# An expert layer on one core: the tokens become the stationary operand, the weights stream in three rounded passes

**Trace summary.** The page is one execution under the profiler, slowest core; times in us unless marked ns, Lnnn a source line. Parts: engine busy times, 40 slices in busy tenths (PEclk is TensorE's granted clock), DMA queues, the critical chain, the costliest instruction groups (busy, mean ns, idle before and its releaser), DMA issues. The chain is left out here.

```text
span 2384.9 us, 33937 instructions
## 1 busy us (share of the span) xinstructions
PE 2177.9 (91%) x14162; PEld 1923.8 (81%) x14162; DVE 909.8 (38%) x1730; ACT 666.9 (28%) x1198; POOL 179.8 (8%) x258
## 2 busy tenths in 40 slices
PE   5995997999999999689995799999999999999998
PEld 5995873555677778578884799999999999999586
DVE  4202653444277596544657111111111111111365
ACT  3311213555243443444331111111111111111465
POOL 0112110000000000010000000001100000000000
PEclk9997997999999999899997899999999999999999
DMA  3212310111312322643222777777776777677221
GB/s 133 107 65 86 111 68 22 23 23 23 116 52 98 99 71 71 205 148 113 101 88 109 267 260 252 261 246 251 252 251 237 256 261 250 232 252 241 57 84 67
DMA packets 195827, 352.22 MB, mean 148 GB/s; under 512 B 21440, under 2 KB 72768, under 8 KB 194272
## 3 DMA queue, kind: packets, MB, share of 16 engines
q1 hardware_dynamic: 177296, 286.24, 35.2%
q0 software_dynamic: 18384, 63.84, 8.2%
HBM read 295.57 MB, written 54.44 MB: 147 GB/s over the span
## 5 line engine op out<-in xcount | busy, mean ns | idle before, releaser
L2076 PE MATMUL ps<-e_x,e_raw 128*128 128x160 f32 x4096 | 561.0, 300 | 0.0
L2076 PEld LDWEIGHTS ps<-e_x,e_raw 128*128 128x128 f32 x4096 | 558.7, 191 | 0.4
L2076 PE MATMUL ps<-e_h,e_raw 128*128 128x160 f32 x2048 | 296.7, 299 | 0.0
L2076 PEld LDWEIGHTS ps<-e_h,e_raw 128*128 128x128 f32 x2048 | 281.6, 190 | 0.9
L2181 ACT ACTIVATE aff_hidden<-ps 128x160 f32<-128x160 f32 x128 | 38.8, 303 | 495.7 <-PE ps L2076 495.7
L2201 DVE TENSOR_TENSOR aff_hidden<-ps,aff_hidden 128x160 f32<-128x160 f32 x128 | 41.5, 324 | 288.7 <-ACT aff_hidden L2181 288.7
L158 PE MATMUL ps<-act_hi,w_hi 128*128 128x512 f32 (+1 forms) x384 | 144.6, 377 | 6.1 <-DVE w_lo L308 4.3
L868 PE MATMUL ps<-a_p,v_ones 128*128 128x512 f32 (+1 forms) x288 | 140.3, 569 | 0.0
L159 PE MATMUL ps<-act_lo,w_hi 128*128 128x512 f32 (+1 forms) x384 | 138.8, 362 | 0.0
L160 PE MATMUL ps<-act_hi,w_lo 128*128 128x512 f32 (+1 forms) x384 | 138.5, 361 | 0.0
L2209 DVE TENSOR_SCALAR e_y_s<-ps,gate_s 128x256 f32<-128x256 f32 x64 | 30.9, 483 | 272.5 <-PE ps L2126 272.5
(11 more groups left out here) (294 smaller groups left out, 3731.1 us busy)
## 6 DMA issues: line engine op xcount, KB each, us to landing
e_raw<-in_w_gate_e SPq DMA_DIRECT2D x32, 2048.0 KB, 7.9
e_raw<-in_w_up_e SPq DMA_DIRECT2D x32, 2048.0 KB, 11.8
e_raw<-in_w_down_e SPq DMA_DIRECT2D x32, 2048.0 KB, 8.3
w_raw<-in_w_blk SPq DMA_DIRECT2D x10, 1024.0 KB, 4.9
w_raw<-fm_scratch SPq DMA_DIRECT2D x80, 128.0 KB, 2.4
w_raw<-in_w_blk SPq DMA_DIRECT2D x16, 512.0 KB, 5.2
fm_scratch<-gate_out POOLq DMA_DIRECT2D x32, 256.0 KB, 2.3
tm_scratch<-m_x POOLq DMA_DIRECT2D x50, 128.0 KB, 2.0
```

The lines of the kernel that those rows point to most:

```text
L2076: last = pe.matmul(ps[:, bank, 0:CAP], raw[slot][:, k, cols], src[:, k, :], start=(k == 0), stop=(k == KT - 1))
```

**Timings so far.**

| | before |
|---|---|
| time, median of three | 2385.9 us |
| span of the profiled execution | 2384.9 us |
| its own time among the three | not singled out; the three lie within 2385.85 and 2388.51 us |
| TensorE busy | 2177.9 us, 91% |
| VectorE busy | 909.8 us, 38% |
| ScalarE busy | 666.9 us, 28% |
| gate and up products, L2076, e_x | 4096 records, 561.0 us |
| down products, L2076, e_h | 2048 records, 296.7 us |
| loads of expert weights | 96 of 2 MB |
| DMA rate in the experts (slices 23 to 36 of 40) | about 250 GB/s |

**Task.**

```python
def expert_choice_ffn(h, w_router, w_gate, w_up, w_down):
    ...
    aff = jax.nn.softmax((tok @ w_router).astype(jnp.float32), axis=-1)
    C = EC_CAPACITY * N // N_EXPERTS                 # 128 (sample), 32 (prompt)
    gate, idx = lax.top_k(aff.T, C)
    xe = tok[idx]
    hid = jax.nn.silu(jnp.einsum("ecd,edf->ecf", xe, w_gate)) * jnp.einsum("ecd,edf->ecf", xe, w_up)
    ye = jnp.einsum("ecf,efd->ecd", hid, w_down) * gate[..., None].astype(tok.dtype)   # d = f = 1024
    out = jnp.zeros_like(tok).at[idx.reshape(-1)].add(ye.reshape(-1, D))
```

**Patch.** For the 128 sample tokens, the tokens (and later the hidden) are the stationary operand and 512 columns of weights stream. Each operand is split into a rounded high part (ScalarE) and the rest (VectorE), and each product is taken as three passes in the rounded type: high by high, high by low, low by high. Each block is split in two units of four 128-row pieces; a ring of four units of high and low parts stands between the splitting and TensorE. For the 32 prompt tokens the products stay in plain fp32, from the unsplit block, with the tokens as a 32-column stationary operand: four such matmuls stand side by side in four column tiles of TensorE, each with another 128 (gate, up) or 256 (down) columns of weights, and gate and up are done for each block right behind the sample's units of that block. The hidden is turned on TensorE instead of the result. The prompt's rows are added as quarters of rows. The per-layer weights of the next stage go through the same ring.

```diff
+            def unit(e, u):
+                b, n = u // 2, (u // 2) % 2
+                bank = (G_BANK, U_BANK, Y_BANK)[b // 2] + n
+                src = (xh, xl) if b < 4 else (hth, htl)
+                hi, lo = ring.halves(e * UNITS + u)
+                pe.wait_ge(S["lo"], e * UNITS + u + 1)
...
+                ks = range(KT)[ring.ks(u)]
+                for k in ks:
+                    last = split3(pe, ps[:, bank, :], [a[:, k, :] for a in src], (hi[:, k, :], lo[:, k, :]), k == 0, k == KT - 1)
+                last.then_inc(S["unit"], 1)
+
+            def prompt(e, slots, src, done):
                 for k in range(KT):
+                    for j in range(GROUP):
+                        at = (j % 2) * QW
+                        last = pe.matmul(ps[j * CAP_P:(j + 1) * CAP_P, P_BANK, 0:QW], src(k), raw[slots[j // 2]][:, k, at:at + QW],
+                                         start=(k == 0), stop=(k == KT - 1), skip_group_check=True)
+                last.then_inc(S[done], 1)
+
+            def gate_or_up(e, b, done):
+                at, n = group(e)[1] * CAP_P, b % 2
+                for k in range(KT):
+                    for j in range(GROUP):
+                        last = pe.matmul(ps[j * CAP_P:(j + 1) * CAP_P, P_BANK, n * P:(n + 1) * P], xp[:, k, at:at + CAP_P],
+                                         raw[b][:, k, j * P:(j + 1) * P], start=(k == 0), stop=(k == KT - 1), skip_group_check=True)
+                last.then_inc(S[done], 1)
...
+            for e in range(E):
+                for u in (0, 1):
+                    unit(e, u)
+                if e:
+                    pe.wait_ge(S["y_p"], e)
+                gate_or_up(e, 0, "pg")
+                for u in (2, 3):
+                    unit(e, u)
+                gate_or_up(e, 1, "pg")
+                for u in (4, 5):
+                    unit(e, u)
+                pe.wait_ge(S["gated_p"], e + 1)
+                gate_or_up(e, 2, "pu")
+                for u in (6, 7):
+                    unit(e, u)
+                turn_hidden(e, 0)
+                gate_or_up(e, 3, "pu")
+                turn_hidden(e, 1)
+                for u in (8, 9):
+                    unit(e, u)
+                turn_hidden_prompt(e)
+                for u in (10, 11):
+                    unit(e, u)
+                if e + 1 < E:
+                    if group(e + 1)[1] == 0:
+                        turn_group(group(e + 1)[0])
+                    turn(e + 1)
+                pe.wait_ge(S["hpt"], e + 1)
+                prompt(e, (4, 5), lambda k: hpt[:, k // GROUP, (k % GROUP) * CAP_P:(k % GROUP + 1) * CAP_P], "pd")
...
         @block.scalar
...
+            def high(w):
+                hi, _ = ring.halves(w)
+                ks, b = ring.ks(w), (w // ring.UNITS) % BLOCKS
+                act.wait_ge(loaded[b], 16 * (w // UNITS) + 16)
+                if w >= AHEAD:
+                    act.wait_ge(S["unit"], w - AHEAD + 1)
+                act.activation(hi[:, ks, :], raw[b][:, ks, :], ACT.Copy).then_inc(S["hi"], 1)
...
         @block.vector
...
+            def low(w):
+                hi, lo = ring.halves(w)
+                ks, b = ring.ks(w), (w // ring.UNITS) % BLOCKS
+                dve.wait_ge(S["hi"], w + 1)
+                dve.tensor_tensor(lo[:, ks, :], raw[b][:, ks, :], hi[:, ks, :].bitcast(F32), ALU.subtract).then_inc(S["lo"], 1)
...
             top.rest(dve)
...
+            for w in range(AHEAD):
+                low(w)
+            turn(0)
```

More of the change, by code:

```diff
@@ L65 @@
 LEVELS = (32, 16, 8, 4, 2, 1)
+WE = 512
 class Chain:
@@ L1816, in place_results @@
         self.posf = sb("t_posf", [E, CAP])
-        self.idx = (sb("idx_s", [CAP_S, E], U32), sb("idx_p", [CAP_P, E], U32))
-        self.gate = (sb("gate_s", [CAP_S, E]), sb("gate_p", [CAP_P, E]))
+        self.idx_s, self.idx_quarters = sb("idx_s", [CAP_S, E], U32), sb("idx_quarters", [P, E], U32)
+        self.gate_s, self.gate_quarters = sb("gate_s", [CAP_S, E]), sb("gate_quarters", [P, E])
         self.idx_group = sb("idx_group", [P, E // GROUP], U32)
@@ L1848, in rest @@
         dve.tensor_copy(self.idx_group[:, :], ps[:, 4, 0:E // GROUP])
[L1849 to L1853, removed]
+        dve.tensor_copy(self.idx_s[:, :], ps[:, 0, 0:E]).then_inc(self.done, 1)
+        for j in range(GROUP):
+            part = slice(j * CAP_P, (j + 1) * CAP_P)
+            dve.tensor_scalar(self.idx_quarters[part, :], ps[part, 1, 0:E], float(GROUP), float(j), ALU.mult, ALU.add)
+        dve.tensor_copy(self.gate_s[:, :], ps[:, 2, 0:E])
+        dve.tensor_copy(self.gate_quarters[:, :], ps[:, 3, 0:E]).then_inc(self.done, 1)
+        dve.wait_ge(self.done, 2)
     def tensor(self, pe):
@@ L1861, in tensor, with __init__, place, ks @@
                       start=True, stop=True, skip_group_check=True)
-        pe.transpose(ps[0:CAP_P, 1, 0:E], self.posf[:, CAP_S:CAP], i16)
         pe.transpose(ps[:, 2, 0:E], self.val[:, 0:CAP_S], i16)
-        pe.transpose(ps[0:CAP_P, 3, 0:E], self.val[:, CAP_S:CAP], i16).then_inc(self.tr_done, 1)
+        for j in range(GROUP):
+            part = slice(j * CAP_P, (j + 1) * CAP_P)
+            pe.matmul(ps[part, 1, 0:E], self.posf[:, CAP_S:CAP], i16, start=True, stop=True, skip_group_check=True)
+            last = pe.matmul(ps[part, 3, 0:E], self.val[:, CAP_S:CAP], i16, start=True, stop=True, skip_group_check=True)
+        last.then_inc(self.tr_done, 1)
+class ExpertRing:
+    UNITS = 2
+    SLOTS = 2
+    def __init__(self, core, mem):
+        sb = lambda name, shape, dt=F32: mem.enter_context(core.nc.sbuf_tensor(name, shape, dt))
+        self.hi, self.lo = (sb("e_" + half, [P, self.SLOTS, KT, WE], F32R) for half in ("hi", "lo"))
+        self.mid = [sb("e_raw2", [P, KT, WE]), sb("e_raw3", [P, KT, WE])]
+        self.pair = sb("e_raw4", [P, 2, KT, WE])
+    def place(self, core, mem):
+        sb = lambda name: mem.enter_context(core.nc.sbuf_tensor(name, [P, KT, WE], F32))
+        self.raw = [sb("e_raw0"), sb("e_raw1")] + self.mid + [self.pair[:, 0], self.pair[:, 1]]
+    def ks(self, u):
+        return slice((u % self.UNITS) * KT // self.UNITS, (u % self.UNITS + 1) * KT // self.UNITS)
+    def halves(self, u):
+        b = u // self.UNITS
+        return self.hi[:, b % self.SLOTS], self.lo[:, b % self.SLOTS]
 class PleProduct:
     EARLY = 5
-    def __init__(self, core, mem):
-        sb = lambda name, shape: mem.enter_context(core.nc.sbuf_tensor(name, shape, F32))
+    def __init__(self, core, ring):
         self.core = core
[L1879 to L1882, removed]
+        flat = [b[:, :, :].rearrange("p k c -> p (k c)") for b in ring.mid]
         self.kt = PLE // P
@@ L1886, in __init__ @@
         self.tail = flat[1][:, self.kt * D:(self.kt + 2) * D]
-        self.body = self.pair[:, :, :, :].rearrange("p a k c -> p (a k c)")
+        self.body = ring.pair[:, :, :, :].rearrange("p a k c -> p (a k c)")
         self.loaded, self.made, self.read = core.kept_sems("l_product", 3)
@@ L1919, in keep, with stage_experts @@
                            ).then_inc(self.read, 1)
-def stage_experts(core, top, spare, x_place, w_ahead, ahead, w_mem):
+def stage_experts(core, top, spare, x_place, ring, ahead):
     nc, io = core.nc, core.io
[L1924 to L1927, removed]
+    UNITS = 12
+    BLOCKS = UNITS // ring.UNITS
+    AHEAD = ring.UNITS * ring.SLOTS
     HALF = KT // 2
-    groups = ((0, CAP_S, 0), (1, CAP_P, CAP_S))
-    w_ahead.place(core, w_mem, "w_ple_gate")
+    QW = D // GROUP
     with core.stage_memory() as mem:
@@ L1933, in stage_experts @@
         top.place_results(core, mem)
-        idx, gate = top.idx, top.gate
-        raw = [sb(f"e_raw{n}", [P, KT, WE]) for n in range(2)] + ahead.ring
+        ring.place(core, mem)
+        raw = ring.raw
         rows = [x_place[:, n * HALF:(n + 1) * HALF, :].rearrange("p k c -> p (k c)") for n in range(2)]
[L1937 to L1946, removed]
-        S["rows_in"], S["prompt_in"], S["added"] = core.kept_sems("e_s_dma", 3)
@@ L1959, in per @@
[L1959 to L1969, removed]
-        block = mem.enter_context(nc.Block())
[L1972 to L1997, removed]
@@ L1999, in skip @@
-        def skip(*_):
-            pass
+        xh, xl = sb("e_xh", [P, KT, P], F32R), sb("e_xl", [P, KT, P], F32R)
+        flat = core.raw[:, :, :].rearrange("p k c -> p (k c)")
+        xp = flat[:, 0:D].rearrange("p (k c) -> p k c", c=P)
+        hth, htl = sb("e_hth", [P, KT, P], F32R), sb("e_htl", [P, KT, P], F32R)
+        hpt = sb("e_hpt", [P, 2, P])
+        ys, yp = flat[:, D:2 * D], sb("e_y_p", [P, QW])
+        at_get = [sb("e_at_get_s", [P, 1], U32), sb("e_at_get_p", [P, 1], U32)]
@@ L2002, in _ @@
+        ps = core.ps
+        G_BANK, U_BANK, Y_BANK, P_BANK, T_BANK = 0, 2, 4, 6, 7
+        x_rows = core.x_res.rearrange("t (j c) -> (t j) c", j=GROUP)
+        group = lambda e: (e // GROUP, e % GROUP)
+        in_half = lambda n: slice(n * HALF, (n + 1) * HALF)
```

(303 more changed lines are left out.)

69 lines of the change are left out of this document (15 added, 54 removed).

**Effect.** New time over old: 0.9582, so faster.

The changed kernel takes 2285.39 us (median of four runs, 2281.56 to 2290.79) against 2385.88 us, a ratio of 0.9582 with a 95% interval from 0.9565 to 0.9598: 100.5 us faster. The prediction was 2300 us, 2255 to 2350. The profiled execution spans 2279.9 us, 105.0 less than the one before.

A forecast was written before the change was run, and what follows sets the result against it. TensorE was taken to bound the experts, 55.4 us each; products, prompt, turns and switches made 49.4 us, plus 0.5 waiting. Saving 5.5 us times 16, less 2 at the start, about 86 us, gave 2300 us, range 2255 to 2350.

The forecast's parts named there:

- the rate of another tiling, 64 by 64: Prompt matmuls in the experts: 34 ns per 128-column record, from 32 records in 1.10 us, against 137 ns untiled 160-column.
- strongest rival: Prompt in the experts: 32-column tiles do not overlap, prompt about 42 us, expert 79, kernel about 2760; slower overall 0.11.
- The forecast of 49.4 us plus 0.5 of waiting: TensorE per expert: matmuls, prompt, turns and switches make 49.4 us, plus 0.5 waiting, against 55.4 before.
- The prompt was put at 13.2 us: Prompt's fp32 matmuls per expert: gate and up 8.8 us at 34 ns a record, down 4.4 at twice that.
- The three-pass products: Sample's products per expert: 144 matmuls of 512 columns at 0.227 us each, 32.7 us.
- turns and changes of form together: TensorE per expert: eighteen turns and some dozen switches between forms add an estimated 3.5 us.
- What was said to be hidden: Splits beside TensorE: twelve cost 22.8 us on ScalarE, 27.3 on VectorE an expert; the four-unit ring hides them.
- The allowance of 0.5 us for the turn of the hidden: Each expert, where the hidden is turned: 0.5 us of waiting allowed.
- The start after the top-k: Before the experts: start about 2 us later, since four VectorE splits now follow the top-k.

**Why the prediction was right.**

The kernel became faster because TensorE, which sets the pace of the experts before and after, needs 48.95 us an expert in place of 55.4; that is 103.7 of the 105.0 us between the two traces. Two parts make it, and neither does without the other.

- **Three rounded passes instead of one fp32 product.** The prediction priced them from the next stage, at 0.227 us for 512 columns. 24 of them, the three passes of eight products, took 5.79 us; the same eight products in plain fp32 took 7.03 us. With plain fp32 products in their place, and all else kept, an expert took 55.9 us and the kernel 2396.1 us, no gain on the kernel before. With the swap and the tiles in place, the rounding is worth 7.0 us an expert, a little more than the whole gain of 6.5. What it would be worth with the weights left as the stationary operand was not run.
- **Four column tiles for the prompt.** The prediction took the rate of another tiling, 64 by 64, and named as its strongest rival that 32-column tiles do not overlap, at about 2760 us. They overlap: 64 records of 128 columns took 1.89 us in four tiles and 7.10 us when all were put in one. That kernel took 2770.2 us, close to what the rival would have cost. The Trainium skill, page "TensorE: Matmul & The Clock Gate", section "Part 3: Packing small matmuls — row/col tiling", says that the start partition of the output picks the column tile and that tiles then run concurrently, with 2.38 times measured for three column tiles. The runs here agree, with 3.8 times for four (7.10 over 1.89 us).
- **The sum.** The forecast of 49.4 us plus 0.5 of waiting was near the 48.95 measured in part by luck: the errors nearly cancelled. The prompt was put at 13.2 us and took 11.2 (30 ns a record of 128 columns, where 34 was assumed, and 57 ns a record of 256, where 69 was assumed). The three-pass products were put at 32.7 us and took 34.5 (six runs of 24, three of 5.8 us between groups of the prompt and three of 5.7 us behind or before turns): a matmul stepped by 0.233 us, not 0.227, which is 0.9 us, and the changes of form add another 0.9, about 0.1 us at the start of a run and 0.1 before a group of the prompt. The Trainium skill, page "TensorEngine Tiling (Array Packing)", section "Key Properties", says that a change of tiling mode drains TensorE. The runs fit that where a run borders a tiled group, and the type is not the reason there: plain fp32 products, sixteen records, took 7.06 us between two such groups and 6.86 between turns, which are untiled. No run here shows the drain itself. Turns took 2.2 us; turns and changes of form together had been put at 3.5. The waits came to 1.0 us on average, where 0.5 was allowed. The sum of 49.9 us an expert was thus 0.9 us too long, 15 us over 16 experts, which is about the distance from 2300 to 2285 us.
- **What was said to be hidden.** The splits did fit: VectorE was 68% and ScalarE 57% busy in the experts. The allowance of 0.5 us for the turn of the hidden was right (0.57 us). A second wait of 0.57 us, at the start of 12 of the experts, where VectorE splits the turned tokens right before TensorE needs them, was not foreseen. The start after the top-k grew by 2.6 us (16.0 to 18.7 us from the turn of its results to the first product), where 2 were forecast because four splits on VectorE follow the top-k. The size was near, but the path was another: VectorE was done with the four splits at 1322.73 us, before the tokens were there at 1323.25, and TensorE waited for the gathers. GpSimd took 2.98 and 2.23 us to issue these beside the splits, 1.04 and 0.99 in the kernel before (the trace's lengths on GpSimd are rough). That the splits slow GpSimd was not tested.
- **What was not argued and turned out to matter.** The prompt's products also fill the time in which VectorE splits. With seven eighths of them left out, TensorE should have lost 9.8 us an expert and lost 3.6, and the kernel took 2229.5 us; most of the rest, 4.3 us, went into longer waits for VectorE, and the granted clock fell from 1.00 to some 0.96 on average. So a prompt cheaper by 9.8 us would have given back little more than a third of it. Doing gate and up for two blocks at once, 256 columns wide, took 2263.8 us, 47.6 us an expert: the longer group covers the wait at the turn, and two of the short groups fall away with their changes of form.

The step of 0.233 us in place of 0.227 is measured, and its cause stays open: in the stage behind the experts of the same changed kernel, ten steps still take 2.27 us (2199.62 to 2201.89).

**What to carry to other kernels.**

Price a change of operands on TensorE by the steps of like instructions in the same trace, start to start, and by type: here eight products took 5.79 us in three passes of the rounded type and 7.03 us in plain fp32, and swapped operands and column tiles without the rounding gained nothing (55.9 us an expert against 55.4 before). Where an operand has only 32 columns, put four outputs in four groups of partitions; the same products in one group cost 3.8 times as much. Work that fills a wait on the bounding engine is worth less than its own length when it is taken out, and short groups between others pay the change of form each time, so make few long ones.

**What the runs showed of the hardware.**

The gain of column tiles reaches nearly four: 64 records of 256 columns took 14.0 us in one tile and 3.66 in four. The line of the kernel with one tile:

```profile
1719.19 14.00 PE L2106 MATMUL ps<-e_raw,e_hpt 128*32 128x256 f32 x64
```

The busy time of the weight loads for gate and up fell alike, from 442.0 to 107.9 us over the kernel.

The first matmuls of the experts ran at half the clock. Busy time by stretch of the changed kernel, the column behind GpSimd is the granted clock:

```profile
1330.00:1334.00 4.00, 3.94 (x9) 3.15 (x10) 0.69 (x1) 0.09 (x1) 2.43 (x5) 0.50 0.83 276
1336.00:1340.00 4.00, 4.00 (x74) 3.16 (x73) 2.32 (x2) 3.09 (x3) 0.00 (x0) 1.00 0.07 29
```

The granted clock had been down since before the top-k: it was 1.00 from 1270 to 1276 us, with TensorE busy 2.43 of the 6 us, and 0.50 from 1280 to 1290, busy 5.86 of the 10. TensorE then stood idle for 17.19 us before the top-k was turned and for 10.76 us more until the tokens arrived. In the first products the clock was still 0.50, the 1.2 GHz level, and a matmul stepped by 0.43 us; then it rose to 1.00, 2.4 GHz, and the step fell to 0.23. The ten slow steps cost about 2 us, once. The kernel before starts its experts at that level too (0.50 from 1320 to 1330 us, 0.75 in the ten after), so it is next to no part of the difference.
